# Bidirectional hybrid encoder layer: folds of the gate row in another stage, fixed PSUM pairs for v tiles, gate products two blocks ahead

**Trace summary.** The page is one execution under the profiler, slowest core; times in us unless marked ns, Lnnn a source line. Parts: engine busy times, 40 slices in busy tenths (PEclk is TensorE's granted clock), DMA queues, the critical chain, the costliest instruction groups (busy, mean ns, idle before and its releaser), DMA issues.

```text
span 1185.7 us, 17242 instructions; the slowest of 8 cores (1167.4 to 1185.7 us)
## 1 busy us (share of the span) xinstructions
PE 1048.0 (88%) x5928; PEld 536.2 (45%) x5928; DVE 537.0 (45%) x1022; ACT 324.6 (27%) x579; POOL 109.0 (9%) x185
## 2 busy tenths in 40 slices
PE   0467898999969899897979897989899999999996
PEld 0323344444435545454545454554444444444442
DVE  4411453543235454454545453646554464464343
ACT  1223343443121111111111111112624334324411
POOL 1100111100000000000000000000111111121111
PEclk9989898999989989898989898989999999999999
DMA  8987899964273756555555647263624634634432
GB/s 274 244 195 168 205 193 236 256 185 183 103 173 103 212 141 164 163 154 148 148 165 149 183 130 201 106 180 99 239 87 162 220 136 160 226 130 157 163 124 89
DMA packets 126332, 200.26 MB, mean 169 GB/s; under 512 B 81270, under 2 KB 85366, under 8 KB 118056
## 3 DMA queue, kind: packets, MB, share of 16 engines
q1 hardware_dynamic: 113256, 169.80, 46.8%
q0 software_dynamic: 12992, 29.36, 11.0%
HBM read 160.99 MB, written 50.74 MB: 179 GB/s over the span
## 4 chain that ended last, share of the span: by engine, by line
PE 69%; DMA 16%; SPq 7%; DVE 3%; issue 3%; ACT 1%; another core or an unknown queue 1%; POOL 0%; DVEq 0%; POOLq 0%; ACTq 0%
PE ps L643 29%; PE ps L682 19%; PE ps L619 15%; DMA sb_wstg<-w_out 7%; SPq L344 4%; DMA glu_scratch<-sb_Gt 4%; PE ps L635 3%; DMA sb_wa<-w_in 2%; DMA sb_ada<-w_ada 2%; PE ps L662 1%; PE ps L652 1%; PE ps L605 1%; SPq L360 1%; ACT sb_vhat L830 1%
## 5 line engine op out<-in xcount | busy, mean ns | idle before, releaser
L643 PE MATMUL ps<-sb_hT,sb_wb 128*128 128x512 bf16 x1024 | 250.3, 401 | 38.4 <-ACT sb_vhat L830 38.4
L619 PE MATMUL ps<-sb_wa,sb_hT 128*128 128x512 bf16 x1024 | 233.0, 389 | 32.6 <-DVE sb_Gt L912 15.7
L643 PEld LDWEIGHTS ps<-sb_hT,sb_wb 128*128 128x128 bf16 x1024 | 101.9, 102 | 159.7 <-issue 64.4
L619 PEld LDWEIGHTS ps<-sb_wa,sb_hT 128*128 128x128 bf16 x1024 | 101.4, 100 | 158.0 <-issue 47.0
L682 PE MATMUL ps<-sb_wout,sb_sga 128*128 128x512 bf16 x512 | 122.7, 383 | 0.0
L912 DVE SCALAR_TENSOR_TENSOR sb_Gt<-sb_th,ps 128x512 bf16<-128x512 bf16 x64 | 43.7, 687 | 173.5 <-ACT sb_th L783 141.0
L682 PE MATMUL ps<-sb_wout,sb_ybt 128*128 128x512 bf16 x512 | 121.4, 380 | 0.0
L725 PE MATMUL ps<-sb_wb,sb_hT 128*128 128x512 bf16 x512 | 115.6, 379 | 0.0
L643 PE MATMUL ps<-sb_hT,sb_wg 128*128 128x512 bf16 x512 | 111.8, 379 | 0.0
L1069 DVE TENSOR_TENSOR sb_ub<-ps,sb_sgb 128x512 bf16<-128x512 f32 x64 | 44.3, 692 | 137.5 <-ACT sb_sgb L838 137.5
L838 ACT ACTIVATE sb_sgb<-ps 128x512 bf16<-128x512 f32 x64 | 38.3, 598 | 227.6 <-PE ps L643 227.6
(11 more groups left out here) (69 smaller groups left out, 856.6 us busy)
## 6 DMA issues: line engine op xcount, KB each, us to landing
sb_T<-taps_scratch SPq DMA_DIRECT2D x32, 1024.0 KB, 8.2
sb_xt<-x SPq DMA_DIRECT2D x32, 512.0 KB, 10.4
sb_hT<-hT_scratch SPq DMA_DIRECT2D x16, 1024.0 KB, 10.9
sb_xres<-x SPq DMA_DIRECT2D x32, 512.0 KB, 3.5
out<-sb_xres POOLq DMA_DIRECT2D x32, 512.0 KB, 3.0
sb_Gw<-glu_scratch SPq DMA_DIRECT2D x8, 1344.0 KB, 14.4
conv_scratch<-sb_Gw SPq DMA_DIRECT2D x8, 1029.0 KB
sb_ada<-w_ada SPq DMA_DIRECT2D x8, 1024.0 KB, 10.9
```

The costliest lines, as they stand in the source:

```text
L619: mm = pe.matmul(ps[:, bs[s], :], lhsT=hT[:, (t // 4) % 2, j, (t % 4) * 128:(t % 4) * 128 + 128], rhs=wa[:, s, j, 512 * u:512 * u + 512], ...
L643: mm = pe.matmul(ps[:, b, :], lhsT=w[:, j, c * 128:(c + 1) * 128], rhs=hT[:, n % 2, j, :], start=(j == 0), stop=(j == KD - 1))
```

**Starting point.**

- time, median of 3 runs: 1185.63 us (1185.13 to 1190.62)
- the profiled execution: its own time, its span: 1187.25 us, 1185.7 us
- TensorE matmul busy: 1048.0 us (88%)
- VectorE / ScalarE / GpSimd busy: 537.0 / 324.6 / 109.0 us
- chain that ended last: TensorE / transfers / load of w_out rows: 69% / 16% / 7.5%
- TensorE idle before L643, released by vhat: 38.4 us
- TensorE idle before L652 and L635, released by vhat: 10.1 and 4.3 us
- second phase, and last phase, on TensorE: about 327 to 822 us, and 822 to 1176 us

**Computes.**

```python
h = rms_norm(x, norm_g) * (1.0 + scale[:, None, :]) + shift[:, None, :]
z = jnp.einsum("bsd,de->bse", h, w_in)                  # 1024 -> 6144
a, a_glu, a_gate, u, v, b_gate = jnp.split(z, SPLITS, axis=-1)
# group A: GLU, depthwise convolution of width 31, LayerNorm, silu, gate
a = depthwise_conv31(a * jax.nn.sigmoid(a_glu)) + conv_b
y_a = jax.nn.silu(layer_norm(a, conv_ln_g, conv_ln_b)) * jax.nn.silu(a_gate)
# group B: spatial gating over chunks of 128 positions, 8 heads
v = layer_norm(v, sg_ln_g, sg_ln_b)
v = einsum("hpq,bnqhd->bnphd", w_s, chunks(v)) + b_s
y_b = u * v * jax.nn.silu(b_gate)
x = x + gate[:, None, :] * (concat([y_a, y_b]) @ w_out)
return rms_norm(x, final_g)
```

**Modification.**

- The fold of rows 2i and 2i + 1 of w_out moves from the third v tile and the third column group (c = 2) to the column groups c = 4 and c = 6.
- The v tiles use fixed bank pairs 0-1, 2-3, 4-5, 0-1, the convolution groups among them banks 6 and 7 in turn; the ring goes on at bank 2 for the u and b stage.
- In the last phase the gate products of blocks 0 and 1 come first, then the transposes of block 0; from there on each block does the transposes of the next block, its output tiles, and the gate products of the block after the next. ScalarE follows the same order; VectorE's order in the last phase is as it was.

```diff
--- before.py
+++ after.py
@@ -29,11 +29,14 @@
             self.p += k - self.p % k
         if self.p + k > self.n:
             self.p = 0
-        self.at[key] = [(b, self.fills[b]) for b in range(self.p, self.p + k)]
-        for m, b in enumerate(range(self.p, self.p + k)):
+        self.use(key, self.p, k)
+        self.p += k
+
+    def use(self, key, first, k=1):
+        self.at[key] = [(b, self.fills[b]) for b in range(first, first + k)]
+        for m, b in enumerate(range(first, first + k)):
             self.fills[b] += 1
             self.history[b].append((key, m))
-        self.p += k
 
     def __getitem__(self, key):
         return self.at[key]
@@ -122,9 +125,10 @@
             P.take(("gatebc",), 2)
     for i in range(NB):
         for q in range(4):
-            P.take(("v", i, q), 2)
+            P.use(("v", i, q), (0, 2, 4, 0)[q], 2)
             for k in conv_at[("v", i, q)]:
-                P.take(("cv", k))
+                P.use(("cv", k), 6 + k % 2)
+        P.p = 2
         for c in range(8):
             if c:
                 P.take(("sp", i, c - 1))
@@ -133,15 +137,20 @@
             for k in conv_at[("u", i, c)]:
                 P.take(("cv", k))
         P.take(("sp", i, 7))
-    for i in range(-1, NB):
+    for i in range(2):
+        for c in range(8):
+            P.take(("gate", i, c))
+    for hh in range(2):
+        P.take(("tr", hh), 2)
+    for i in range(NB):
         if i + 1 < NB:
-            for c in range(8):
-                P.take(("gate", i + 1, c))
             for hh in range(2):
                 P.take(("tr", 2 * (i + 1) + hh), 2)
-        if i >= 0:
-            for q in range(4):
-                P.take(("out", i, q), 2)
+        for q in range(4):
+            P.take(("out", i, q), 2)
+        if i + 2 < NB:
+            for c in range(8):
+                P.take(("gate", i + 2, c))
 
     with contextlib.ExitStack() as st:
         def sem(name):
@@ -653,6 +662,12 @@
                                    rhs=wsT[:, h, :], start=True, stop=True)
                 mm.then_inc(full[b], 1)
 
+            def gates(i):
+                n = NB + i
+                pe.wait_ge(ld_hT[n % 2], 16 * (n // 2 + 1))
+                for c in range(8):
+                    fm(("gate", i, c), wg, n, c)
+
             def c_transposes(hb):
                 bs = claim(("tr", hb))
                 for t in range(2 * hb, 2 * hb + 2):
@@ -742,17 +757,18 @@
 
             pe.wait_ge(ld_wg, 32)
             pe.wait_ge(s_ident, 6)
-            for i in range(-1, NB):
+            for i in range(2):
+                gates(i)
+            for hh in range(2):
+                c_transposes(hh)
+            for i in range(NB):
                 if i + 1 < NB:
-                    n = NB + i + 1
-                    pe.wait_ge(ld_hT[n % 2], 16 * (n // 2 + 1))
-                    for c in range(8):
-                        fm(("gate", i + 1, c), wg, n, c)
                     for hh in range(2):
                         c_transposes(2 * (i + 1) + hh)
-                if i >= 0:
-                    for q in range(4):
-                        out_tile(i, q)
+                for q in range(4):
+                    out_tile(i, q)
+                if i + 2 < NB:
+                    gates(i + 2)
 
 
         def act_prog(ac):
@@ -787,6 +803,16 @@
                 ac.wait_ge(*filled(("gate", i, c)))
                 ac.activation(out=sga[i % 2][:, c, :], in_=ps[:, bank(("gate", i, c)), :],
                               func=AF.Silu).then_inc(s_sga, 1)
+
+            def square(t):
+                q = t % 4
+                ac.wait_ge(s_add, 2 * (t + 1))
+                if t:
+                    ac.wait_ge(s_osq, t)
+                if t >= 4:
+                    ac.wait_ge(s_oms, t - 3)
+                ac.activation(out=junk3[:], in_=xres[:, q, :], func=AF.Square,
+                              accum_out=ss2[:, q:q + 1]).then_inc(s_osq, 1)
 
             def conv_silu(hb):
                 if hb >= 2:
@@ -838,24 +864,21 @@
                     ac.activation(out=sgb[:, c % 2, :], in_=ps[:, bank(("b", i, c)), :],
                                   func=AF.Silu).then_inc(s_sgb, 1)
 
-            for i in range(-1, NB):
+            for i in range(2):
+                ac.wait_ge(st_C[i], 16 * (NB // 2))
+                for c in range(8):
+                    gate_silu(i, c)
+            for hh in range(2):
+                conv_silu(hh)
+            for i in range(NB):
                 if i + 1 < NB:
-                    for c in range(8):
-                        if i + 1 < 2 and c == 0:
-                            ac.wait_ge(st_C[i + 1], 16 * (NB // 2))
-                        gate_silu(i + 1, c)
                     for hh in range(2):
                         conv_silu(2 * (i + 1) + hh)
-                if i >= 0:
-                    for q in range(4):
-                        t = 4 * i + q
-                        ac.wait_ge(s_add, 2 * (t + 1))
-                        if t:
-                            ac.wait_ge(s_osq, t)
-                        if t >= 4:
-                            ac.wait_ge(s_oms, t - 3)
-                        ac.activation(out=junk3[:], in_=xres[:, q, :], func=AF.Square,
-                                      accum_out=ss2[:, q:q + 1]).then_inc(s_osq, 1)
+                for q in range(4):
+                    square(4 * i + q)
+                if i + 2 < NB:
+                    for c in range(8):
+                        gate_silu(i + 2, c)
 
 
         def dve_prog(ve):
@@ -1053,8 +1076,6 @@
                                      op0=ALU.add).then_inc(s_vms, 1)
                     for k in conv_at[("v", i, q)]:
                         conv_evac(k)
-                    if q == 2:
-                        fold(2 * i)
                     ve.wait_ge(s_vrs, t + 1)
                     ve.scalar_tensor_tensor(out=vnm[:, sl:sl + 1], in0=vmv[:, sl, 0:1], scalar=-1.0,
                                             in1=vrs[:, sl:sl + 1], op0=ALU.mult, op1=ALU.mult).then_inc(s_vnm, 1)
@@ -1070,8 +1091,8 @@
                                      op=ALU.mult).then_inc(s_ub, 1)
                     for k in conv_at[("u", i, c)]:
                         conv_evac(k)
-                    if c == 2:
-                        fold(2 * i + 1)
+                    if c in (4, 6):
+                        fold(2 * i + (c - 4) // 2)
                 spatial(i, 7)
 
             for t in range(4):
```

**Estimate beforehand.** The prediction took TensorE, through its remaining waits, to set the time where the change acts. Its terms, -70 + 13 + 5 + 14 = -38 us, taken as -34 us for clock slowing, gave 1152 us, range 1136 to 1168 us.

**After the run.** Change in run time: -3.0%.

The changed kernel took 1150.22 us (median of 4 runs, 1149.35 to 1153.06) beside 1185.91 us for the kernel before on the same chip: 0.9695 of its time, 95% interval 0.9665 to 0.9726.

The account below looks back on a forecast made before the run.

Parts of the forecast that it names:

- Moving the folds removes 52.8 us of waits and about 18 us of slow matmuls: v stage of each block: with folds behind the u and b products, TensorE's waits and slow matmuls, some 70 us, go.
- The next block's first v tile waits for the bank of the last spatial product: Block ends: the first v tile claims bank 1 before it is emptied, about 1.9 us in seven blocks, 13 us.
- Four convolution groups on two banks in the last block: Last block: four groups behind each v tile share two banks that VectorE empties behind its statistics, estimated to cost 5 us.
- The new order at the start of the last phase lays a chain bare: Start of last phase: gate products ahead of the transposes uncover a 23.3 us VectorE and ScalarE chain, costing about 14 us.
- the later blocks would neither gain nor lose: Last phase, later blocks: the new order is free because the output products cover the chain; no cost.
- Short gaps may slow the clock too: TensorE after new short gaps: slower clock, up to 2 us each; the sum of -38 us was taken as -34 us.
- The strongest way to the other side: Shorter blocks: gaps slow the clock and tap and window transfers become the next wait, leaving 1192 us; no separate chance given.

**Why the prediction was right.**

The measured cause first: before the change VectorE, in the middle of each block's v tiles, waited for a row of w_out to land (60.6 us over eight blocks), the normalisation of the third and fourth tile stood behind that wait in its program order, and TensorE, which needed their banks (in block 0 the normalised tiles themselves), idled 52.8 us and lost 18.9 us more to matmuls at a lower clock right after. With the folds moved behind the u and b products, and nothing else changed, the kernel took 0.9391 of its time (0.9362 to 0.942). With the folds left where they were and the rows only loaded half a block earlier it took 0.951 (one run). The other two parts of the change cost about 36 us (0.9695 against 0.9391 of 1186 us) and no run was faster for them. VectorE's wait in the trace before (us in total, times, longest):

```profile
DVE sb_wout L943 <- DMA sb_wstg<-w_out: 60.6, 8, 10.9
```

The prediction was 1152 us, and 1150.22 us was measured. Its steps:

- *Moving the folds removes 52.8 us of waits and about 18 us of slow matmuls.* Right in both. No wait for the normalised v tiles is left in the trace after; the second phase was 70.0 us shorter with the folds moved alone. Of those 70.0 us, 52.8 us are the waits and 18.9 us the slow matmuls, less 1.2 us of a new wait for a load of taps and 1.7 us of slow matmuls behind it; 1.2 us are open. The third bank pair was not needed for this: with two pairs and the folds moved the waits were gone, and with the bank pairs alone changed the time stayed the same (0.9989, 0.9971 to 1.0007).
- *The next block's first v tile waits for the bank of the last spatial product, 1.9 us in seven blocks, 13 us.* Right: 13.0 us in seven waits of at most 1.9 us. With the v tiles put on other pairs, so that this bank is claimed two tiles later, the waits and the slow matmuls behind them vanished and the second phase was 15.1 us shorter.
- *Four convolution groups on two banks in the last block, an estimate of 5 us.* Somewhat high: 3.8 us in four waits.
- *The new order at the start of the last phase lays a chain bare that gate products had covered, 14 us.* Right: the stretch from the first gate product to the first output tile went from 37.1 to 51.1 us. With that order alone the kernel took 1.0102 of its time (1.0067 to 1.0136). That the later blocks would neither gain nor lose was right too: from the first output tile to the end it was 327.0 us before and 326.3 us after.
- *Short gaps may slow the clock too, up to 2 us each; 4 us were added for it.* Near in size, but by luck: two of the seven waits of 1.9 us were followed by sixteen matmuls in 5.3 instead of 3.6 us, 3.4 us together, and nothing in the prediction said why two. With the bank pairs alone changed, six of the same seven waits were followed by slow matmuls.
- *The strongest way to the other side was that shorter blocks make the transfers of taps the next wait.* It did not come: a wait for a load of taps showed only in the runs with the folds alone moved and with the rows loaded earlier, once in each, 1.2 and 1.3 us.

The terms close within 1 us. In the second phase the rows give -52.8 - 18.9 + 13.0 + 3.8 + 3.4 = -51.5 us, where the trace has 494.7 to 443.9, -50.8 us; +14.0 us follow at the start of the last phase, and -0.7 us to the end. That is -37.5 us in the spans of the profiled executions (1185.7 to 1148.2), and -35.7 us in the medians.

How so much waiting came from loads of 512 KB (a median of 11.7 us from issue to landing) is seen in VectorE's order: the fold had nothing to do with v, but the instructions of the third tile's normalisation stood behind it. The Trainium skill, TensorE: Matmul & The Clock Gate, section "Architectural detail: the array is 16× 32×32, not 1× 128×128", says that ScalarE and VectorE take their queues strictly in order. The trace agrees: the third tile's 0.15 us correction of the mean, whose inputs were there at 530.6 us, ran at 539.07 us, right after the fold, which had waited for its row until 537.92 us.

```profile
530.05 0.55 POOL L523 TENSOR_TENSOR sb_vrs<-sb_vrs,sb_negh 128x1 f32<-128x1 f32 x1 [4.09 <-DVE sb_vrs L1052]
...
539.07 0.15 DVE L1059 SCALAR_TENSOR_TENSOR sb_vnm<-sb_vmv,sb_vrs 128x1 f32<-128x1 f32 x1
```

The clock's part is read from the rows that follow a wait. Behind the waits for the normalised tiles (4.3 to 10.1 us), weight loads came 0.43 us apart for most of the sixteen matmuls that follow (5.3 to 6.1 us from start to start for the sixteen, block by block, and 3.45 us in the steady state), and the granted clock was 0.94 over each of blocks 1 to 7 and 0.90 over block 0. After the change it was 1.00 in the blocks whose first tile started at full speed. Two weight loads and one block before the change, then five windows after it (us; busy us of TensorE's matmuls, weight loads, VectorE, ScalarE, GpSimd; clock; transfers):

```profile
543.18 0.15 PEld L643 LDWEIGHTS ps<-sb_hT,sb_wb 128*128 128x128 bf16 x1 [0.27 <-issue]
543.61 0.15 PEld L643 LDWEIGHTS ps<-sb_hT,sb_wb 128*128 128x128 bf16 x1 [0.28 <-issue]
...
515.50:577.00 61.50, 55.55 (x358) 30.77 (x356) 30.47 (x62) 10.67 (x17) 2.19 (x4) 0.94 0.57 160
...
547.40:602.15 54.75, 52.54 (x346) 30.07 (x353) 30.66 (x62) 10.57 (x16) 2.20 (x4) 1.00 0.64 176
602.15:656.90 54.75, 52.55 (x346) 30.02 (x353) 30.66 (x62) 10.57 (x16) 2.20 (x4) 1.00 0.62 180
656.90:713.40 56.50, 54.27 (x347) 30.50 (x354) 30.66 (x63) 10.57 (x16) 2.20 (x4) 0.97 0.62 175
713.40:770.80 57.40, 53.20 (x347) 30.08 (x355) 30.03 (x60) 10.19 (x16) 2.20 (x4) 1.00 0.47 144
770.80:821.90 51.10, 33.28 (x190) 17.47 (x193) 22.10 (x46) 21.67 (x43) 5.04 (x8) 0.83 0.47 165
```

The third row after the change is a block with a slow start (0.97, 1.75 us longer than the two above it), and the last the bare chain (0.83: idle stretches of TensorE of 11.1 us and three times 2.1 to 2.2 us). The Trainium skill, TensorE: Matmul & The Clock Gate, Part 1, section "Wait — 56ns, not 53.3ns?", has 512-column matmuls starting 426.7 ns apart at 1.2 GHz and 215.7 ns at 2.4 GHz; the trace agrees, with weight loads 0.43 us apart behind a wait, and sixteen matmuls in 3.45 us, 0.216 us each, in the steady state.

**What to carry to other kernels.**

Where an in-order engine waits for a transfer, look at what stands behind that wait in its order: a side job (here two folds a block) belongs where the engine has slack, or its load has to be issued a stage earlier; either cured the stall wherever it was applied. Of a change with several parts, price each part by its own rows: here one part brought the whole gain, and the two others gave half of it back. Here the fixed banks had no wait left to hide once the folds were moved, and the order further ahead had none in the later blocks; ask of every bank who was its last user, and of every product moved ahead which chain it covered where it stood.

**What the runs showed that was not expected.**

Taking away waiting time did not take away the time. With the bank pairs alone TensorE waited 47.2 us in the second phase instead of 52.8 us, in 23 waits instead of 8, and the phase was as long as before (495.4 against 494.7 us). Slow groups of sixteen matmuls cost about 19 us in both; the rest of the difference lies around the shorter waits and was not taken apart.

Gaps of the same length also differed in what followed. Of seven gaps of 1.7 to 1.9 us in the changed kernel two were followed by sixteen matmuls in 5.3 us and five by sixteen in 3.6 us. With the bank pairs alone changed the same gap stands behind the same products, and there six of seven were followed by slow ones, as in this row:

```profile
520.51 5.30 PE L729 MATMUL ps<-sb_wb,sb_hT 128*128 128x512 bf16 x16 [1.89 <-DVE sb_tt L933]
```

Over all eight cores it was 13 of 56 gaps in the changed kernel and 44 of 56 there. A gap of 1.2 us, in the kernel with the folds alone moved, was followed by sixteen slow matmuls as well. So neither the length of a gap nor the work right before it tells what follows; what does, the runs do not show.
